# Experts in bit-reversed order of their token counts, a first norm applied in columns, and norms by tile

## The diff under test

The positions of the experts are computed on the chip. Expert 0 stays first; the others are ranked by falling token count, and position p holds the rank whose four bits are those of p reversed (so rank 1 is at position 8, rank 2 at 4, rank 3 at 12, rank 4 at 2, rank 5 at 10). This takes about fourteen more small VectorE steps in the routing of each layer. The first norm scales the tokens by their deviation only and transposes them while the modulation weights land; these have places of their own in the arena, and the modulation is applied on the transposed tokens from columns that TensorE turns, one column group of 128 at a time. The first projection weights are loaded between the two groups of modulation weights. All other norms take statistics tile by tile instead of by pairs of tiles. The router multiplies with its own weights as the stationary operand, four column groups at a time, and adds the partial sums with a small second matmul.

```diff
+    first_key = -np.arange(E, dtype=float)
+    first_key[0] = 16.0 * SLOTS + 1
+    parts["tie"] = np.tile(first_key, (P, 1))
+    parts["turn"] = np.tile([int(format(i, "04b")[::-1], 2) for i in range(E)], (P, 1))
...
-            early = [(part, u) for _, part in MOD_EARLY for u in range(MU)]
-            for pu in early[:ND]:
-                mod_load(0, pu)
+            def early_load(m):
+                part = MOD_EARLY[m][1]
+                for u in range(MU):
+                    sp.dma_start(early_slot(m * MU + u).rearrange("p (k n) -> p k n", k=2),
+                                 io["w_mod"][0, u * 256:(u + 1) * 256, part * D:(part + 1) * D].rearrange("(p k) n -> p k n", k=2)
+                                 ).then_inc(*dma(f"early{m * MU + u}"))
+
             for s, src in enumerate((io["x"], io["ctx"])):
-                sp.dma_start(xres[:, 2 * s:2 * s + 2, :], src.rearrange("b (t p) d -> p (b t) d", p=P)).then_inc(*dma("xin", s))
-            sp.dma_start(rw[:, :, :], io["router_w"].rearrange("(k p) e -> p k e", p=P)).then_inc(*dma("rw", 0))
-            sp.dma_start(rbias[:, :], io["router_bias"].rearrange("(a e) -> a e", a=1).to_broadcast([P, E])).then_inc(*dma("rw", 1))
-            for pu in early[ND:]:
-                mod_load(0, pu)
+                sp.dma_start(xres[:, 2 * s:2 * s + 2, :], src.rearrange("b (t p) d -> p (b t) d", p=P)).then_inc(*dma(f"xin{s}"))
+            early_load(0)
             for l in range(DEPTH):
                 w = io["w_in"][l]
                 cols = {"v": C_V, "gate": C_GATE, "nq": C_NQ, "nk": C_NK, "nv": C_NV}
 
                 if l == 0:
-                    sp.wait_ge(*past("rows_mix1", 0))
                     dense_load(("in", l, "qk"), wide(w[:, C_QK:C_QK + UW]))
...
+                    for s_ in range(2):
+                        act.wait_ge(*past(f"xin{s_}"))
+                        for t in (2 * s_, 2 * s_ + 1):
+                            if t:
+                                own()
+                            did(act.activation(junk, xres[:, t, :], ACT.Square, accum_out=stat[:, 24 + t:25 + t]), "sumsq", l, "mix", t)
+                        sl = slice(28 + 2 * s_, 30 + 2 * s_)
+                        act.wait_ge(*past("nvar", l, "mix", s_))
+                        did(act.activation(stat[:, sl], stat[:, sl], ACT.Sqrt), "nstd", l, "mix", s_)
+                    for t in range(NT):
+                        did(act.copy(xT0[:, 0:4, t * P:(t + 1) * P],
+                                     full("xt", t, 0)[:, :].rearrange("p (k n) -> p k n", k=4)), "w_act", "xt", t, 0)
                     sub_high(0)
                     sub_high(1)
+                    for kk in range(KD):
+                        act.wait_ge(*past("h1col", kk))
+                        did(act.copy(hTh[:, kk, :], xT0[:, kk, :]), "ht_hi", l, kk)
...
-                def stats(s):
-                    for t in (2 * s, 2 * s + 1):
-                        dve.wait_ge(*past("sumsq", l, which, t))
-                    var = stat[:, 28 + 2 * s:30 + 2 * s]
-                    did(dve.tensor_scalar(var, stat[:, 24 + 2 * s:26 + 2 * s], 1.0 / D, EPS, ALU.mult, ALU.add), "nvar", l, which, s)
-                    dve.wait_ge(*past("nstd", l, which, s))
+                def stats(t):
+                    dve.wait_ge(*past("sumsq", l, which, t))
+                    var = stat[:, 28 + t:29 + t]
+                    did(dve.tensor_scalar(var, stat[:, 24 + t:25 + t], 1.0 / D, EPS, ALU.mult, ALU.add), "nvar", l, which, t)
+                    dve.wait_ge(*past("nstd", l, which, t))
                     did(dve.reciprocal(var, var))
...
+                else:
+                    for t in tiles:
+                        ready(t)
+                        stats(t)
+                        apply(t)
+                        if t and which != "fin":
+                            turned(t - 1)
+                    if which != "fin":
+                        turned(tiles[-1])
...
+            for s_ in range(2):
+                for t in (2 * s_, 2 * s_ + 1):
+                    dve.wait_ge(*past("sumsq", 0, "mix", t))
+                var = stat[:, 28 + 2 * s_:30 + 2 * s_]
+                did(dve.tensor_scalar(var, stat[:, 24 + 2 * s_:26 + 2 * s_], 1.0 / D, EPS, ALU.mult, ALU.add), "nvar", 0, "mix", s_)
+                dve.wait_ge(*past("nstd", 0, "mix", s_))
+                did(dve.reciprocal(var, var))
+                own()
+                for t in (2 * s_, 2 * s_ + 1):
+                    did(dve.tensor_scalar(hT[:, t * D:(t + 1) * D], xres[:, t, :], stat[:, 28 + t:29 + t], None, ALU.mult), "xn", t)
+            for t in range(NT):
+                did(dve.tensor_copy(xT0[:, 4:8, t * P:(t + 1) * P],
+                                    full("xt", t, 1)[:, :].rearrange("p (k n) -> p k n", k=4)), "w_dve", "xt", t, 1)
+
+            def mod_columns(m):
+
                 for u in range(MU):
-                    mod_out(ml, part, u)
+                    mod_out(*MOD_EARLY[m], u)
+                b = full("mcol", m)[:, 0:2 * P].rearrange("p (i g q) -> p i g q", i=2, g=4)
+                did(dve.tensor_copy(mcol[:, m, :, :].rearrange("p (g i) s -> p i g s", g=4), b[:, :, :, 0:2]), "w_dve", "mcol", m)
+
+            mod_columns(0)
...
+                    def low(kk):
+                        dve.wait_ge(*past("ht_hi", l, kk))
+                        did(dve.tensor_tensor(hTl[:, kk, :], xT0[:, kk, :], hTh[:, kk, :].bitcast(F32), ALU.subtract), "ht_lo", l, kk)
+
                     sub_low(0)
                     sub_low(1)
+                    mod_columns(1)
+                    own()
+                    for t in range(NT):
+                        dve.wait_ge(*emptied("xt", t, 0))
+                    for kk in range(KD):
+                        for s_ in range(2):
+                            x = xT0[:, kk, s_ * SEQ:(s_ + 1) * SEQ]
+                            did(dve.tensor_scalar(x, x, mcol[:, 0, kk, s_:s_ + 1], mcol[:, 1, kk, s_:s_ + 1], ALU.mult, ALU.add),
+                                *(("h1col", kk) if s_ else ()))
+                        if kk:
+                            low(kk - 1)
+                    low(KD - 1)
...
-                step(dve.tensor_tensor_scan(inc, ones[:, 0:E], nbk, 0.0, ALU.mult, ALU.add))
-                step(dve.tensor_tensor(tmp16, inc, nbk, ALU.subtract))
+
+                def square(i):
+                    return oh_at[:, i * E * E:(i + 1) * E * E].rearrange("p (a b) -> p a b", a=E)
+
+                rank, nbp = rt[:, GR, 0:E], rt[:, GR, 16:32]
+                step(dve.scalar_tensor_tensor(tmp16, cnt, 16.0, cst("tie"), ALU.mult, ALU.add))
+                step(dve.tensor_tensor(square(0), row(tmp16, E), bc(tmp16, E), ALU.is_gt))
+                step(dve.tensor_reduce(rank, square(0), AX.X, ALU.add))
+                step(dve.tensor_tensor(square(1), bc(cst("turn"), E), row(rank, E), ALU.is_equal))
+                step(dve.tensor_tensor(square(0), square(1), row(nbk, E), ALU.mult))
+                step(dve.tensor_reduce(nbp, square(0), AX.X, ALU.add))
+                step(dve.tensor_tensor_scan(inc, ones[:, 0:E], nbp, 0.0, ALU.mult, ALU.add))
+                step(dve.scalar_tensor_tensor(nbp, nbp, -1.0, inc, ALU.mult, ALU.add))
+                step(dve.tensor_tensor(square(0), square(1), bc(nbp, E), ALU.mult))
+                step(dve.tensor_reduce(tmp16, square(0).rearrange("p a b -> p b a"), AX.X, ALU.add))
+                step(dve.tensor_tensor(square(0)[0:1], square(1)[0:1], row(iota(E), E)[0:1], ALU.mult))
+                eid = rt[0:1, GR, 32:48]
+                step(dve.tensor_reduce(eid, square(0)[0:1], AX.X, ALU.add))
+                delta = rt[0:1, GR, 48:64]
+                step(dve.tensor_tensor(delta[:, 0:E - 1], eid[:, 1:E], eid[:, 0:E - 1], ALU.subtract))
+                step(dve.tensor_copy(delta[:, E - 1:E], eid[:, 0:1]))
...
+                step(dve.memset(tt[:, :, E - 1:E], 1.0))
+                step(dve.tensor_tensor(tt, tt, delta.rearrange("p (a e) -> p a e", a=1).to_broadcast([1, TAB, E]), ALU.mult))
                 step(dve.tensor_reduce(tab[:, 0:TAB], tt, AX.X, ALU.add))
-                step(dve.tensor_scalar(tab[:, 0:TAB], tab[:, 0:TAB], float(E - 1), None, ALU.min))
                 step(dve.tensor_copy(tab[:, TAB:TAB + 1], inc[0:1, E - 1:E]))
                 step(dve.memset(tab[:, TAB + 1:TAB + 2], 1.0))
-                step(dve.tensor_tensor(tab[:, TAB + 2:2 * TAB + 1], tab[:, 1:TAB], tab[:, 0:TAB - 1], ALU.is_gt))
+                step(dve.tensor_tensor(tab[:, TAB + 2:2 * TAB + 1], tab[:, 1:TAB], tab[:, 0:TAB - 1], ALU.not_equal))
...
+            for t in range(NT):
+                pe.wait_ge(*past("xn", t))
+                for c in range(2):
+                    b = take(pe, "xt", t, c)
+                    for kk in range(4):
+                        mm = pe.transpose(b[:, kk * P:(kk + 1) * P], hT[:, t * D + (4 * c + kk) * P:t * D + (4 * c + kk + 1) * P], ident)
+                    full(mm, "xt", t, c)
```

(172 more changed lines are left out.)

38 lines of the change are left out of this document (19 added, 19 removed).

## What the kernel has to compute

```python
for l in range(DEPTH):
    mx = jnp.split((s_lat @ w_mod[l] + b_mod[l])[:, None, :], 6, axis=-1)
    ...
    hx = rmsnorm(x, g_mix[l]) * (1 + mx[1]) + mx[0]
    ...
    px = jnp.split(hx @ w_in[l], split_at, axis=-1)
    ...
    x = x + mx[2] * y_x
    h2x = rmsnorm(x, g_ffn[l]) * (1 + mx[4]) + mx[3]
    ...
# moe(h, ...): two experts of one group of four for each token
aff = jax.nn.sigmoid((h @ router_w).astype(jnp.float32))
sel = aff + router_bias.astype(jnp.float32)
...
# for each block of tokens of one expert
(jax.nn.silu(xe @ wg[e]) * (xe @ wu[e])) @ wd[e]
...
return rmsnorm(x, g_final)
```

## Baseline

| what | us |
|---|---|
| time, median of 3 (lowest, highest) | 2009.97 (2006.13, 2018.46) |
| profiled execution, its span | 2009.45, 2007.6 |
| experts of layer 0: first gate matmul, end of last down | 498.98, 1105.0 |
| experts of layer 1: first gate matmul, end of last down | 1444.10, 1978.39 |
| DMA share of layer 0's experts 600 to 740, 841 to 967 | 0.89, 1.01 |
| TensorE busy over the span | 1716.1 (85%) |

### Profiler output for the unedited kernel

One profiled execution on the slowest core, in us unless ns is written; L12 is line 12 of the kernel. 1 busy time (PEld: TensorE's weight loads), 2 busy tenths in 40 slices (PEclk: granted clock), 3 DMA queues, 4 the chain that ended last, 5 costly groups with the idle time before them and its releaser, 6 DMA issues.

```text
span 2007.6 us, 50439 instructions
## 1 busy us (share of the span) xinstructions
PE 1716.1 (85%) x21836; PEld 1100.7 (55%) x21836; DVE 491.9 (25%) x959; ACT 315.4 (16%) x664; POOL 173.4 (9%) x300
## 2 busy tenths in 40 slices
PE   3799999795999997899978399998599997787983
PEld 1578677444566663466545388664456654443541
DVE  0434566634000000000000645663400000000002
ACT  1232322210000000000000433421110000000001
POOL 4300010100000000000000430000000000000000
PEclk9799998895999999999999699988699999999997
DMA  8652244670168999999998495348159999999995
GB/s 286 178 158 74 84 148 140 220 292 30 59 232 308 369 403 412 408 400 401 407 408 306 137 232 146 134 147 340 70 199 399 382 408 413 407 413 407 405 406 210
DMA packets 122951, 551.05 MB, mean 274 GB/s; under 512 B 18498, under 2 KB 46436, under 8 KB 73732
## 3 DMA queue, kind: packets, MB, share of 16 engines
q1 hardware_dynamic: 91092, 487.85, 62.2%
q0 software_dynamic: 17424, 49.67, 8.9%
q10 hardware_dynamic: 14368, 12.59, 2.1%
HBM read 520.98 MB, written 29.07 MB: 274 GB/s over the span
## 4 chain that ended last, share of the span: by engine, by line
PE 63%; DMA 22%; DVE 8%; ACT 2%; SPq 2%; issue 2%; ACTq 0%; POOL 0%; DVEq 0%; POOLq 0%
PE ps L2067 22%; DMA arena<-in_w_gate 11%; PE ps L2082 10%; DMA arena<-in_w_down 8%; PE ps L1809 7%; PE ps L1988 4%; PE ps L1803 4%; PE ps L1888 2%; PE ps L1760 2%; DMA dring<-in_w_mod 2%; PE ps L1856 2%; PE ps L2047 2%; PE ps L1879 1%; PE ps L2055 1%; SPq L672 1%
## 5 line engine op out<-in xcount | busy, mean ns | idle before, releaser
L2067 PE MATMUL ps<-arena 128*32 128x256 f32 x11264 | 644.3, 384 | 68.4 <-DMA arena<-in_w_gate 39.1
L2067 PEld LDWEIGHTS ps<-arena 128*32 128x32 f32 x11264 | 357.3, 111 | 339.8 <-DMA arena<-in_w_gate 57.4
L2082 PE MATMUL ps<-arena 128*32 128x256 f32 x5632 | 328.4, 382 | 30.5 <-DMA arena<-in_w_down 24.3
L2082 PEld LDWEIGHTS ps<-arena 128*32 128x32 f32 x5632 | 178.2, 110 | 157.6 <-issue 39.0
L1723 DVE TENSOR_TENSOR arena<-arena,ps 128x256 f32<-128x256 f32 x88 | 33.2, 418 | 805.2 <-ACT arena L1096 805.1
L1096 ACT ACTIVATE arena<-ps 128x256 f32<-128x256 f32 x88 | 29.0, 381 | 562.5 <-PE ps L2067 562.5
L851 POOL COPY idx<-idx 64x1 int32 x44 | 7.8, 177 | 989.3 <-PE ps L2047 989.3
L1717 DVE COPY arena<-ps 128x512 f32<-128x512 f32 x46 | 31.8, 692 | 249.0 <-PE ps L2047 249.0
L1988 PE MATMUL ps<-dring,arena 128*128 128x512 f32 x192 | 84.7, 602 | 2.2 <-ACT arena L1075 2.2
L1108 ACT COPY arena<-ps 128x256 f32<-128x256 f32 x88 | 28.5, 376 | 367.0 <-PE ps L2082 367.0
L1760 PE MATMUL ps<-dring,scol 128*32 128x256 f32 x768 | 64.6, 470 | 22.1 <-DMA dring<-in_w_mod 22.1
(11 more groups left out here) (257 smaller groups left out, 1760.5 us busy)
## 6 DMA issues: line engine op xcount, KB each, us to landing
arena<-in_w_gate SPq DMA_DIRECT2D x128, 1024.0 KB, 14.4
arena<-in_w_up SPq DMA_DIRECT2D x128, 1024.0 KB, 16.6
arena<-in_w_down SPq DMA_DIRECT2D x128, 1024.0 KB, 21.4
dring<-in_w_mod SPq DMA_DIRECT2D x48, 1024.0 KB, 5.6
dring<-in_w_in SPq DMA_DIRECT2D x12, 1536.0 KB, 11.9
yd<-arena ACTq DMA_DIRECT2D x176, 64.0 KB, 7.8
rows<-modd POOLq DMA_DIRECT2D x20, 512.0 KB, 5.8
dring<-in_w_out SPq DMA_DIRECT2D x4, 1536.0 KB, 8.0
```

Of the source, the lines that this page charges most:

```text
L2067: mm = pe.matmul(psum[j][32 * g:32 * g + 32, at:at + QW], xT3[:, kk, 32 * j:32 * j + 32], w[:, c * D + g * QW:c * D + (g + 1) * QW], start ...
L2082: mm = pe.matmul(psum[3 + j][32 * g:32 * g + 32, 0:QW], gT4[:, j, c, 32 * m:32 * m + 32], w[:, c * D + g * QW:c * D + (g + 1) * QW], start ...
```

## Measured

New time over old: 0.9736, so faster.

The changed kernel takes 1957.72 us (median of 4 runs, 1954.25 to 1960.51) against 2008.17 us before (4 runs). The ratio is 0.9736, 95% interval 0.9709 to 0.9762: faster by about 50 us, where 95 were forecast. The profiled execution took 1956.84 us, its span is 1955.0.

A forecast was written before the change was run, and what follows sets the result against it. TensorE was taken to bound layer 0's experts nearly throughout, DMA layer 1's from the second block. Savings of 37 + 27 + 26 + 5 = 95 us gave 1914 us, range 1897 to 1933 us.

The forecast's parts named there:

- the small terms: Routing adds some 5 us per layer, last projection and router return about 6, norms 1 to 3 each: 5 us saved.
- The gain of layer 1's experts: Layer 1's expert stage: DMA binds from the second block, ending near 1951 us instead of 1978, 27 us saved.
- the end of the stage: Layer 1's experts: fifteen loads of 31.8 us and token traffic, about 484 us from 1465, end near 1951 us.
- The gain of layer 0's experts: Layer 0's expert stage: TensorE binds nearly throughout, 24 blocks being 546 us against 606 taken; 37 us saved.
- the stall that stays: Layer 0's experts: about 10 us of stall stay at each triple of one-block experts, the last hidden in the tail.
- The gain at the start: Kernel start: first projection near 44 us instead of 72.9, its first job running slower; 26 us saved.
- slower first job: Kernel start: the first projection's first job runs slower behind the column steps, within the 26 us saved there.
- the norm's share: The remaining norms, taken tile by tile, were to give 1 to 3 us each.
- The way to the other side: Both expert stages: DMA at 410 GB/s limits, waits only shift, weight traffic refills the start; 2020 us; slower given 0.01.

## Looking back

### Why the prediction was right in direction and wrong in size

The forecast was 1914 us, in a range of 1897 to 1933; measured were 1957.72 us, 50 us under the kernel before instead of 95.

**The main cause of the gain was named rightly: a mixed order of the experts lets their loads run beside the matmuls, and the start no longer waits for a way through DRAM.** A block costs TensorE 22.77 us, a new expert 12 MB of loads, and with a ring for one expert the two only overlap where experts of several blocks stand between experts of one. With all other parts of the change in place, the experts put back in the order of their numbers took 1985.16 us, so the order is worth 27 us. The remaining 23 to 25 us come almost wholly from the start, where the first projection begins at 51.0 us instead of 72.9. Put in falling order without reversing the bits, the kernel took 2042.93 us: it is the mixing that gains, not the ranking.

**The main cause of the shortfall is how the expert stages end and stall.** Of the 42 us missing in the traces (45 by the medians), 15 are in layer 0's experts, where two runs of one-block experts cost TensorE 14 and 12.5 us instead of one costing 10, and 12 are in layer 1's, where 18.8 us of work stand behind the last load. The rest is 4 us at the start and 11 us in the small terms.

**The gain of layer 1's experts was put at 27 us and measured 14.7. The step that failed is the end of the stage: the work behind the last load was put at nothing.** The prediction priced the stage, from the first load that waits for a slot, as fifteen loads of 31.8 us and some token traffic, 484 us, and let it end with them (1465 and 484 make 1949 us, while it said 1951). The loads were sized well: they took 479.3 us at 406 GB/s, where the kernel before took 497.1 us at 391 GB/s for the same bytes. So the order won 17.8 us there, of some 21 that were to be had. But behind the landing of the last weights came 18.8 us of work: the rest of that expert's down, its stores, and the last block's down. Together they make the 498.2 us measured. Before the change the same work took 15.8 us, and the 3 us between are the granted clock of the last block's down: 0.70 and 10.1 us in this execution, 1.00 and 7.1 us in the kernel before and in a run of the new kernel that only loads 2 MB of modulation rows later in layer 0, whose layer 1 took 517.6 us instead of 519.6. With the experts back by number layer 1's took 531.5 us, so 11.9 of the 14.7 us are the order's, and the last 2.8 are no more than such differences between traces. That the stage is set by its bytes was shown by taking some away: with a quarter of the down columns loaded in layer 1, its experts took 465.0 us instead of 519.6 and TensorE was busy for 460 of them. With the same columns left out and the experts by number they took 470.3 us, so there the order's worth fell from 11.9 to 5.3 us.

**The gain of layer 0's experts was put at 37 us and measured 21.7. The step that failed is the stall that stays.** The prediction let TensorE set the pace nearly throughout, with 10 us lost at the first run of three one-block experts and the second run hidden in the tail. The first run lost 14 us (three blocks in 82.7 us, at 22.77 us each 68.3). The second run was not hidden: the last two blocks, from 994.8 us to the end of the last down at 1064.8, took 70.0 us, where one block at full pace and the last block of the kernel before (34.7 us from its gate to its end) make 57.5. The reversal of bits puts small experts at the last three positions of each half of the layer, and the last three have no large expert behind them. Half of that second loss, 12.5 us, was another transfer: 2 MB of modulation rows that GpSimd loads as soon as its own work is done. With these rows loaded after the experts the stage was 6.2 us shorter and the stretch behind it 6.2 us longer. The other half fits the loads of the one-block experts, as DMA was at a share of 1.02 up to 1056 us; no run separates it.

**The gain at the start was put at 26 us and measured 21.9.** The trace shows the mechanism: no way through DRAM, no late weight load, transposes out of the way; no run takes these three apart. The forecast was a first projection near 44 us, 28.9 us sooner, less about 3 us for a slower first job. It missed in two places. The work between the last modulation unit and the first projection had been given about 1 us; it takes 5.9 us (45.08 to 50.95), for the unit's own matmuls, the row's bias, two transposes, the copy of the columns and the first column's scaling and split, with TensorE at a granted clock of 0.50. And the last unit is used 1.8 us later than before, not at the same time. The slower first job did not show: from the first projection matmul to the same group of matmuls of a later projection it is 68.5 us, and was 69.5. Why the last modulation unit lands where it does is open: with the convolution weights held back, which share DMA with it, it was used at 44.70 us instead of 45.08.

**The small terms were put at 5 us gained and came out 5.7 us lost.** From the first matmul of the output projection to the first gate it is 100.8 us instead of 99.6 in layer 0 and 68.0 instead of 68.2 in layer 1: the shorter router and the norm by tile pay for the new routing steps, not more. In layer 0 the stretch from the output projection to the routing's first step fell by 4.0 us, where 6 and the norm's share had been counted, and the routing itself grew by 5.2 us, as forecast. Between the first projection and the output projection the changed kernel lost 2.2 us; kernels with the same work up to there differed by up to 4 us in the start of the first gate (480.5, 483.0, 484.3 us), so this is no finding. The final norm by tile lost 1.9 us where a gain was expected. ScalarE loads a table between the square and the root, 1.28 us here, and VectorE stands behind it before it has combined the second tile. With both tiles made ready first, the last stretch was 29.9 us instead of 31.1, so 1.2 of the 1.9 us are this. The Trainium skill, in "ScalarE: Activation LUTs" under "What ACT_TABLE_LOAD costs", gives about 1.283 us for the load and 1.380 us more for a drain. The trace agrees with the first (1941.96 to 1943.24 us); of the second it shows nothing behind the load, as the root begins at 1943.25 us.

**The way to the other side did not come.** It was that DMA's pace would limit both layers' experts, that the new order would only shift TensorE's waits, and that the time would be 2020 us. Its core was half the truth: in layer 1 DMA's pace is the limit in the new order, at 406 GB/s until the last weights land, and nearly was before, at 391 GB/s, which is why the gain stayed small there. The Trainium skill, in "DMA: Bandwidth & Descriptors" under "Where 436 GB/s comes from", puts the HBM side of one core at about 358 GB/s and the port side at 435 GB/s, and under "Measured (HBM→SBUF, 128 partitions, SWDGE, issued from GpSimd)" it has 425 GB/s for a transfer of 16 MB with the pair's other core idle. Here, with the program on one core, 408 GB/s held for 399 us, so by this trace the lower figure does not bind.

### What to carry to other kernels

Before pricing a new order or a better overlap, take the whole stage's bytes and DMA's full pace from the trace. The loads at that pace, plus the work that stands behind the last load, are the floor: here about 476 and 16 us of 513, so that some 21 us could be won at most, and 14.7 were. Where a ring holds one expert, large and small ones should alternate. By the trace the last position should not be one of a run of small ones, though no run tried another end; other transfers that start near the end of such a stage lengthen it, here by a little more than their bytes cost. Splitting a norm by tile costs where the engine that combines the second tile must first wait for another engine's statistics; where it pays, no run here shows.

### What the runs showed of the hardware

The full-size loads kept 408 to 411 GB/s over hundreds of microseconds with TensorE busy beside them. When 2 MB of rows were broadcast to all partitions beside them, the units of 1 MB came every 3.8 to 4.0 us instead of every 2.4 to 3.1 us, and the stage grew by 6.2 us: a little more than the rows' own bytes at 408 GB/s, 5.1 us.

The same 128 matmuls of a last block's down took 7.1 us at a granted clock of 1.00, 8.4 to 8.8 us at 0.81 to 0.84 and 10.1 us at 0.70, and which of these it was differed between executions of the same work.
